# Output weights on two ring slots, and the modulation dealt out over more stages and more of it to VectorE

**Trace summary.** One profiled execution on the slowest core, in us unless ns is written; L12 is line 12 of the kernel. 1 busy time (PEld: TensorE's weight loads), 2 busy tenths in 40 slices (PEclk: granted clock), 3 DMA queues, 4 the chain that ended last, 5 costly groups with the idle time before them and its releaser, 6 DMA issues.

```text
span 2405.0 us, 31500 instructions
## 1 busy us (share of the span) xinstructions
PE 2278.3 (95%) x12427; PEld 1488.5 (62%) x12427; DVE 847.1 (35%) x1503; ACT 846.4 (35%) x1580; POOL 958.8 (40%) x763
## 2 busy tenths in 40 slices
PE   6999999999999998999999998999999999999997
PEld 5677777876777776887877775444444444444442
DVE  5455433135553424335445521221222222222223
ACT  5344444443444444444335633221211212111111
POOL 5577665885666568886454670000000000000000
PEclk9999999999999999999999998999999999999998
DMA  8677665586776564342324249999999999999996
GB/s 317 282 280 293 267 270 225 200 331 246 282 291 269 225 254 143 140 175 106 108 106 175 95 187 413 425 427 427 429 428 428 429 429 428 428 430 428 428 427 247
DMA packets 60812, 716.63 MB, mean 298 GB/s; under 512 B 11024, under 2 KB 11632, under 8 KB 17184
## 3 DMA queue, kind: packets, MB, share of 16 engines
q1 hardware_dynamic: 58800, 712.25, 72.7%
q10 hardware_dynamic: 1904, 2.86, 0.3%
HBM read 710.85 MB, written 4.24 MB: 297 GB/s over the span
## 4 chain that ended last, share of the span: by engine, by line
issue 40%; PE 16%; DVE 2%; ACT 1%; DMA 1%; DVEq 0%; POOLq 0%; POOL 0%; ACTq 0%
PE bank L387 5%; PE bank L441 2%; PE bank L397 2%; PE bank L451 1%; DMA weight_ring<-in_w_in_dram 1%; ACT w_hi_parts L2533 1%; PE bank L538 0%; PE bank L644 0%; PE bank L546 0%; PE bank L543 0%; PE bank L490 0%; PE bank L492 0%; PE bank L373 0%; PE bank L483 0%; DVE weight_ring L1187 0%
## 5 line engine op out<-in xcount | busy, mean ns | idle before, releaser
L2207 POOL TENSOR_TENSOR weight_ring_parts<-weight_ring,w_hi_parts 128x512 fp32r<-128x512 f32 (+2 forms) x736 | 932.5, 1299 | 453.1 <-ACT w_hi_parts L2533 451.4
L2533 ACT ACTIVATE w_hi_parts<-weight_ring 128x1024 fp32r<-128x1024 f32 (+2 forms) x368 | 376.3, 1041 | 429.2 <-PE bank L2295 170.9
L1542 POOL TENSOR_TENSOR rms_out<-rms_in,minus_half 128x2 f32<-128x2 f32 x2 | 1.4, 697 | 966.2 <-DVE rms_in L1888 953.2
L1625 PE MATMUL bank<-weight_ring,qk_t 128*64 128x512 f32 x1024 | 230.6, 606 | 15.8 <-DMA weight_ring<-in_expert_w_up_dram 15.8
L2284 PE MATMUL bank<-w_hi_parts,h_t_parts 128*128 128x512 f32 (+1 forms) x768 | 214.7, 403 | 2.2 <-ACT w_hi_parts L2533 2.2
L2284 PE MATMUL bank<-w_hi_parts,x_res_parts 128*128 128x512 f32 (+1 forms) x768 | 198.6, 382 | 0.0
L2295 PE MATMUL bank<-weight_ring_parts,h_t_parts 128*128 128x512 f32 (+1 forms) x768 | 193.3, 380 | 0.0
L1625 PEld LDWEIGHTS bank<-weight_ring,qk_t 128*64 128x64 f32 x1024 | 77.9, 140 | 165.5 <-issue 165.5
L2284 PEld LDWEIGHTS bank<-w_hi_parts,h_t_parts 128*128 128x128 f32 x768 | 133.6, 190 | 47.0 <-issue 19.8
L2284 PEld LDWEIGHTS bank<-w_hi_parts,x_res_parts 128*128 128x128 f32 x768 | 140.6, 189 | 29.7
L2295 PEld LDWEIGHTS bank<-weight_ring_parts,h_t_parts 128*128 128x128 f32 x768 | 139.8, 188 | 28.5
(11 more groups left out here) (478 smaller groups left out, 3429.4 us busy)
## 6 DMA issues: line engine op xcount, KB each, us to landing
weight_ring<-in_w_in_dram SPq DMA_DIRECT2D x64, 2048.0 KB, 8.1
weight_ring<-in_ada_w_dram SPq DMA_DIRECT2D x48, 2048.0 KB, 12.4
weight_ring<-in_expert_w_gate_dram SPq DMA_DIRECT2D x32, 2048.0 KB, 26.9
weight_ring<-in_expert_w_up_dram SPq DMA_DIRECT2D x32, 2048.0 KB, 18.3
weight_ring<-in_expert_w_down_dram SPq DMA_DIRECT2D x32, 2048.0 KB, 24.0
weight_ring<-in_w_out_dram SPq DMA_DIRECT2D x24, 2048.0 KB, 8.5
proj<-in_expert_w_gate_dram SPq DMA_DIRECT2D x16, 2048.0 KB, 26.8
proj<-in_expert_w_up_dram SPq DMA_DIRECT2D x16, 2048.0 KB, 16.1
```

The lines of the kernel that those rows point to most:

```text
L1625: last = mm(bank[side][s, :], m.xg[:, 8 * j + k, s], weights(hu + e, 8)[:, k, :], start=j == 0 and k == 0, stop=j == 1 and k == 7)
L2207: last = nc.gpsimd.tensor_tensor(weights(split, True)[:, at], weights(split, False)[:, at], rounded(split)[:, at].bitcast(f32), ALU.subtract)
L2533: A_(rounded(split), weights(split, False), ACT.Copy).then_inc(w_hi_ready, 1)
```

**Timings so far.**

| | before |
|---|---|
| time, median of 3 runs | 2400.09 us (2399.78 to 2400.22) |
| profiled execution, its span | 2405.0 us |
| TensorE busy | 2278.3 us, 95% |
| VectorE busy | 847.1 us, 35% |
| mean granted TensorE clock | 0.984 |
| layers | up to about 905 us of the span |
| loads of the modulation's weights | 48 of 2 MB |

**Computes.**

```python
for l in range(2):                                   # the "layers"
    proj = rmsnorm(x, norm_g[l]) @ w_in[l]           # 2048 x 5824
    y = three_kinds_of_attention(proj) * silu(gates) # 256 x 2048
    x = x + y @ w_out[l]                             # 2048 x 2048
x = rmsnorm(x, final_norm)

mod = silu(c) @ ada_w + ada_b                        # 2048 x 12288, one row
sh1, sc1, g1, sh2, sc2, g2 = split(mod, 6)
h = rmsnorm(x) * (1 + sc1) + sh1
x = x + g1 * hybrid_mixer(h)
x = x + g2 * mixture_of_experts(rmsnorm(x) * (1 + sc2) + sh2)
out = rmsnorm(x, final_norm_g)
```

**Patch.** The output weights' halves alternate between slots 0 and 1, and the modulation's weights keep slots 2 and 3 in the late stages too. Twelve units a layer are dealt to other stages: stages 7, 9, 11 and 12 of the first layer and 7, 11, 12 and 15 of the second have none, and stages 13 to 15 (13 and 14 in the second) get one each. Units that VectorE sums go from 10 to 15, and units on TensorE from 14 to 9. In stages 12 to 15 the list of loads is `SPREAD`. In the second block the first load of input weights is listed ahead of the constants.

```diff
-BY_VECTOR = ((0, 2, 4, 5, 6), (1, 2, 4, 5, 6))
+MOD_STAGES = ((0, 1, 2, 3, 4, 5, 6, 8, 10, 13, 14, 15), (0, 1, 2, 3, 4, 5, 6, 8, 9, 10, 13, 14))
+BY_VECTOR = ((0, 2, 4, 5, 6, 13, 14, 15), (1, 2, 4, 5, 6, 13, 14))
+LATE_FOLD = ({14: 3, 15: 2}, {14: 3, 15: 4})
+SPREAD = ((("o", 0), ("o", 1), ("a", 13, 0), ("a", 13, 1), ("o", 2), ("o", 3), ("a", 14, 0), ("o", 4), ("a", 14, 1), ("o", 5),
+           ("a", 15, 0), ("o", 6), ("a", 15, 1), ("o", 7)))
...
-                    keys.append((("w", l, s, j), n % 2, ("piece", l * NPC + FIRST[s] + 4 * j + 4)))
-                for j in (0, 1):
-                    keys.append((("a", l, s, j), 2 + j, ("ada", l * 24 + 2 * s + j + 1)))
-            for h in range(8):
-                keys.append((("o", l, h), h % RING, ("piece", l * NPC + FIRST[12] + 4 * h + 4)))
+                    keys.append((("w", l, s, j), (n + l + 1) % 2, ("piece", l * NPC + FIRST[s] + 4 * j + 4)))
+                for j in (0, 1) if s in MOD_STAGES[l] else ():
+                    keys.append((("a", l, s, j), 2 + j, ("ada", 2 * nth_mod(l, s) + j + 1)))
+            for kind, *at in SPREAD:
+                if kind == "o":
+                    keys.append((("o", l, at[0]), (at[0] + l + 1) % 2, ("piece", l * NPC + FIRST[12] + 4 * at[0] + 4)))
+                elif at[0] in MOD_STAGES[l]:
+                    keys.append((("a", l, *at), 2 + at[1], ("ada", 2 * nth_mod(l, at[0]) + at[1] + 1)))
...
@@ VectorE, behind the tasks of stage 13; mods(l, p, to) does multiply-adds up to number `to` of 16
+            mod_at.k = 0
+            mods(l, 13, 7)
...
             add_x(l, 0)
+            mods(l, 13, MODS)
             add_x(l, 1)
-            for n in (0, 1):
-                x_remainder(l + 1, n) if l < LAYERS - 1 else scaled(n)
+            next_x(0)
+            mod_at.k = 0
+            mods(l, 14, 3)
+            add_row(l, 13)
+            next_x(1)
+            mods(l, 14, MODS - 1)
             add_x(l, 2)
-            x_remainder(l + 1, 2) if l < LAYERS - 1 else scaled(2)
+            mods(l, 14, MODS)
+            if l < LAYERS - 1:
+                mod_at.k = 0
+                mods(l, 15, 1)
+                add_row(l, 14)
+                mods(l, 15, 7)
+                next_x(2)
+                mods(l, 15, MODS)
+            else:
+                next_x(2)
+                add_row(l, 14)
```

More of the change, by code:

```diff
@@ L93, with nth_mod @@
 MODS = 16
-BY_VECTOR = ((0, 2, 4, 5, 6), (1, 2, 4, 5, 6))
+MOD_STAGES = ((0, 1, 2, 3, 4, 5, 6, 8, 10, 13, 14, 15), (0, 1, 2, 3, 4, 5, 6, 8, 9, 10, 13, 14))
+BY_VECTOR = ((0, 2, 4, 5, 6, 13, 14, 15), (1, 2, 4, 5, 6, 13, 14))
 FOLD_AT = {0: 1, 1: 1, 2: 1, 3: 1, 4: 1, 5: 1}
+LATE_FOLD = ({14: 3, 15: 2}, {14: 3, 15: 4})
+SPREAD = ((("o", 0), ("o", 1), ("a", 13, 0), ("a", 13, 1), ("o", 2), ("o", 3), ("a", 14, 0), ("o", 4), ("a", 14, 1), ("o", 5),
+           ("a", 15, 0), ("o", 6), ("a", 15, 1), ("o", 7)))
+def nth_mod(l, s):
+    return l * 12 + MOD_STAGES[l].index(s)
 MOD_AT = {4: {("mla_rope", 0, 0): 4, ("mla_rope", 0, 1): 9, "end": 16}, 5: {("soft", "M0", 0): 2, ("soft", "M0", 1): 5, ("soft", "M1", 0): 9, "end": 16},
@@ L291, in second_sync, with half @@
     a, ring = m.a, m.ring
+    w, wo = a["w_in_2"][0], a["w_out_2"][0]
+    def half(key, src, width):
+        if HALVES.free[key][0] == "piece":
+            sp.wait_ge(m.pc_used, HALVES.free[key][1])
+        i = HALVES.slot[key]
+        sp.dma_start(ring[:, i, 0:8 * width], src).then_inc(m.w_in[i], 16)
     sp.wait_ge(m.o_used, LAYERS * PER["o"] + 1)
+    sp.dma_start(m.fn_late, a["final_norm"][D // 2:D].rearrange("(a n) -> a n", a=1).partition_broadcast(P)).then_inc(m.fn_in, 16)
+    half(("w2", 0, 0), w[ORDER2[0], 0], U)
     sp.wait_ge(m.mod_out, 16 * 24)
-    sp.dma_start(m.fn_late, a["final_norm"][D // 2:D].rearrange("(a n) -> a n", a=1).partition_broadcast(P)).then_inc(m.fn_in, 16)
     lev = m.cb[:, :, :].rearrange("p k n -> p (k n)")
@@ L305, in second_sync @@
         sp.dma_start(dst, src).then_inc(m.cst2_in, 16)
[L306 to L312, removed]
     for p, u in enumerate(ORDER2):
         hi = min((u + 1) * U, N_IN)
-        for j in (0, 1):
+        for j in (0, 1) if p else (1,):
             half(("w2", p, j), w[u, j] if u < 10 else a["w_in_2_rest"][j], hi - u * U)
@@ L2154, in _ @@
                 _, _, s, j = key
-                half(key, a["ada_w_2"][0, l * 12 + s, j])
+                half(key, a["ada_w_2"][0, nth_mod(l, s), j])
                 if s == 0 and j == 1:
@@ L2326, in ada @@
                 pe.wait_ge(half_ready, 1)
-            if p not in BY_VECTOR[l]:
+            if p in MOD_STAGES[l] and p not in BY_VECTOR[l]:
                 pe.wait_ge(td_copied, td.now())
@@ L2337, in ada @@
                 td.next()
-            elif p not in FOLD_AT:
+            elif p in MOD_STAGES[l] and p not in FOLD_AT:
                 fold(l, p)
@@ L2343, in fold @@
             pe.wait_ge(td_copied, td.now())
-            pe.wait_ge(ada_used, 24 * l + 2 * p + 2)
+            pe.wait_ge(ada_used, 2 * nth_mod(l, p) + 2)
             nc.tensor.matmul(psTD[0:1, :], half[:, 0:1], ada_sum, start=True, stop=True).then_inc(row_summed, 1)
@@ L2485, in _ @@
                 if u == 0:
+                    later += [(1, lambda: fold(l - 1, 15))] if l and 15 in MOD_STAGES[l - 1] else []
                     later += [((X_AT[3][1] if l else 0), lambda n=n: x_chunk(l, n)) for n in range(4) if n == 3 or not l]
@@ L2502, in _ @@
                         later.append((X_AT[n][1], lambda n=n: x_chunk(l + 1, n)))
+                if u in LATE_FOLD[l]:
+                    later = sorted(later + [(LATE_FOLD[l][u], lambda: fold(l, u - 1))], key=lambda x: x[0])
                 unit(l, u, later, out_free)
@@ L2637, in task, with load_b @@
                         A_(y_pair(j, "hi"), psTA[:, :], ACT.Copy).then_inc(y_hi_ready, 1)
-        def load_b(l, p):
-            act.dma_start(ada_b[:, :], a["ada_b_2"][0:1, (l * 12 + p) * U:(l * 12 + p + 1) * U]).then_inc(row_b, 16)
+        def load_b(n):
+            act.dma_start(ada_b[:, :], a["ada_b_2"][0:1, n * U:(n + 1) * U]).then_inc(row_b, 16)
         def store_row(l, p):
[L2645 to L2648, removed]
+            n = nth_mod(l, p)
+            act.wait_ge(row_ready, n + 1)
+            act.dma_start(mod[0:1, n * U:(n + 1) * U], ada_row[:, :]).then_inc(mod_out, 16)
+            if n + 1 < LAYERS * 12:
+                load_b(n + 1)
         def last_squares(n):
@@ L2680, in _ @@
                 A_(cosT[:, :, :], dist[:, 1, 0:64].rearrange("p (t n) -> p t n", t=TT), ACT.Sin).then_inc(setup_a, 1)
-                load_b(0, 0)
+                load_b(0)
             else:
@@ L2686, in _ @@
                 x_rounded(l, 3)
+                store_row(l - 1, 15)
             act.wait_ge(lam_in, l + 1)
@@ L2703, in _ @@
                 split_to(q + sum_place(p) + AHEAD)
-                store_row(l, p)
+                if p in MOD_STAGES[l]:
+                    store_row(l, p)
             out = l < LAYERS - 1
@@ L2716, in _ @@
                     x_rounded(l + 1, n)
+                store_row(l, 13)
                 split_to(q + FIRST[15] + AHEAD)
@@ L2720, in _ @@
                 x_rounded(l + 1, 2)
+                store_row(l, 14)
             else:
@@ L2725, in _ @@
                 last_squares(1)
+                split_to(q + FIRST[14] + 3 + AHEAD)
+                store_row(l, 13)
                 split_to(q + FIRST[15] + AHEAD)
                 last_squares(2)
+                split_to(q + FIRST[15] + 4 + AHEAD)
+                store_row(l, 14)
         split_to(LAYERS * NPC + AHEAD)
@@ L2941, in mods @@
         def mods(l, p, to):
-            acc = psO[:, :] if p < 6 else bank[2 * ((sums(p) + 1) % 2)][:, :]
+            acc = psO[:, :] if p < 6 or p > 12 else bank[2 * ((sums(p) + 1) % 2)][:, :]
             while mod_at.k < to:
                 k = mod_at.k
-                n = 24 * l + 2 * p
-                if k == 0 and p >= 6:
+                n = 2 * nth_mod(l, p)
+                if k == 0 and 6 <= p < 12:
                     dve.wait_ge(pj_copied, 16 * l + sums(p))
@@ L2968, in add_row @@
         def add_row(l, p):
-            n = l * 12 + p
+            n = nth_mod(l, p)
             dve.wait_ge(row_b, 16 * (n + 1))
@@ L2980, in add_row @@
             else:
-                dve.wait_ge(row_summed, l * len(BY_VECTOR[0]) + sum(x < p for x in BY_VECTOR[l]) + 1)
+                dve.wait_ge(row_summed, sum(len(x) for x in BY_VECTOR[:l]) + BY_VECTOR[l].index(p) + 1)
                 V.scalar_tensor_tensor(ada_row[:, :], psTD[0:1, :], -2.0, ada_b[:, :], ALU.mult, ALU.add).then_inc(td_copied, 1)
@@ L3021, in _ @@
                 add_x(l - 1, 3)
+                add_row(l - 1, 15)
                 x_remainder(l, 3)
@@ L3058, in _ @@
                     mods(l, p, MODS)
-                add_row(l, p)
+                if p in MOD_STAGES[l]:
+                    add_row(l, p)
                 mod_at.k, mod_at.table = 0, MOD_AT.get(p + 1, {})
@@ L3075, in _ @@
```

(11 more changed lines are left out.)

**Forecast.** It took TensorE's instructions to bound the layers and loads at about 428 GB/s the experts. About 30 us of waits against 13 saved made 17 us slower: 2417 us, 2403 to 2430 for 8 in 10, slower at 0.80.

**After the run.** The edit cost 1.5% of the run time.

The changed kernel took 2436.07 us (median of 4 runs, 2434.68 to 2436.48), against 2399.94 us for the kernel before on the same chip: 1.0146 times as long, 95% interval 1.0134 to 1.0158, or 36.1 us slower. The profiled execution of the changed kernel has a span of 2434.5 us. That of the kernel before (2405.0) was about 5 us longer than its timed median, and the part behind the layers lasted between 1447 and 1456 us in the seven profiles. It was longest, 1456.2 and 1455.9 us, in the two kernels whose second block does not list its first load of input weights ahead of the constants; whether that part of the change gave back a few microseconds is not shown, since no run changed it alone. The profiles are therefore compared over the layers alone: the last stage ended at 948.8 us before and at 985.8 us after.

What follows compares the result with a forecast made beforehand.

Steps and rivals of the forecast that it cites:

- about 6 us at stage 14 of the first layer: Output half 4, issued behind unit 14's first half, lands near 447 to 448.5 us, wanted before 442: about 6 us wait.
- 10 at stage 15: First layer: output half 6, held behind unit 14's multiply-add 8, lands near 475 us, wanted by 465: about 10 us.
- 6 in the middle of stage 15: First layer: output half 7 waits for unit 14's last multiply-add, lands at 17 us into the stage, wanted at 11.
- 6 at stage 14 of the second layer: The second layer repeats only the first layer's first wait, for an output half at stage 14: 6 us.
- 11.5 to 13.4: Landing time of an output half with another 2 MB load on the queue; a lone load takes 8.5 us.
- The change saves 5 x 2.6, about 13 us: In the layers, five modulation units leave TensorE at 3.6 us each, replaced by folds of 1.0 us each.
- TensorE is busy without gaps and its instructions set the pace: Premise for the layers: what they win or lose reaches the end, since the load-bound experts behind simply start earlier or later.
- perhaps 2 us of tight loads: Second layer: a possible further loss of 2 us, on top of its repeated 6 us wait.

**Why the prediction was wrong.**

The direction and the place were right, and the size was off by half: 17 us slower was forecast, within 2403 to 2430, and 36.1 us was measured.

**The main cause of the slowdown, shown.** SyncE issues loads in the order of one list and stands still at a load whose slot is not free. In stages 13 to 15 each output half stood behind a modulation half that had to wait for VectorE's multiply-adds, and TensorE ran dry. With nothing changed but the order, output halves first, the kernel took 2408.63 us in place of 2436.07: 27.4 us of the 36.1. TensorE's waits for rounded weights fell from 32.1 to 2.7 us with it. Of these 27.4 us, 11.7 went when the modulation loads were cut to an eighth of their size at the same places in the list, which is the transfer of the data ahead; the other 15.7 came back only with the order, which is mostly the list standing still (33.7 us at one place).

**The forecast waits came; that their sum fits is in part luck.** The prediction worked out each wait from VectorE's schedule: about 6 us at stage 14 of the first layer, 10 at stage 15, 6 in the middle of stage 15, 6 at stage 14 of the second layer and 2 more, 30 in all. The trace shows 8.8, 11.2, none, and 7.0, with small ones 27.9 us for the late stages of both layers. The first was longer than forecast because the two loads behind each other took 14.2 us and not 11.5 to 13.4, and because the rounding between load and matmul (1.2 us) was left out. The wait in the middle of stage 15 did not come. The last multiply-add of unit 14, for which the load of output half 7 stood in the list, ended at 479.2 us, 5 us behind the end of stage 14's work, as forecast; but stage 15 had not begun, because it waited until 485.4 us for half 6. The two waits overlapped, and the prediction had added them.

**The step that failed: "The change saves 5 x 2.6, about 13 us".** It rests on the premise that TensorE is busy without gaps and its instructions set the pace. TensorE's work did shrink so (50.6 to 32.5 us of units, against some 5 us of added folds). But the five units of 3.5 us, 17.5 us in all, were taken from the first 13 stages, and these gained only 9.0 us: in either layer stage 13 came 4.5 us sooner than before (in the second layer counted from stage 1, so that stage 0 is left for the sum below). Of these 9.0 us, 8.1 were gained in the two stages 12. With some 4 us of folds added in stages 14 and 15, 5 us were saved and not 13.

For three of the five units the time was no saving. Stages 7 and 9 of the first layer and 7 of the second got 10.4 us shorter in all, and the stages behind them (8, 10 and 8) longer by 5.6, 4.9 and 5.6 us, 16.1 in all. The unit had stood at the end of a stage, where it also gave the next stage's second load, which is issued when the stage before has used up the slot, 3.5 us more to land. Without it stage 8 of the first layer began at 250.5 in place of 253.5, but its second load was issued at 250.5 (250.0 before) and rounded at 258.3 (258.5 before). SyncE's issue and ScalarE's rounding, the kernel before first and the changed one below it:

```profile
250.05 0.33 SPq L2143 DMA_DIRECT2D weight_ring<-in_w_in_dram  x1
258.49 1.06 ACT L2533 ACTIVATE w_hi_parts<-weight_ring 128x1024 fp32r<-128x1024 f32 x1 [4.62 <-DMA weight_ring<-in_w_in_dram]
259.46 0.58 ACT L2539 ACTIVATE p_t<-bank 128x512 f32<-128x512 f32 x1
```

```profile
250.46 0.33 SPq L2158 DMA_DIRECT2D weight_ring<-in_w_in_dram  x1
258.33 1.06 ACT L2551 ACTIVATE w_hi_parts<-weight_ring 128x1024 fp32r<-128x1024 f32 x1 [4.04 <-DMA weight_ring<-in_w_in_dram]
259.30 0.58 ACT L2557 ACTIVATE p_t<-bank 128x512 f32<-128x512 f32 x1
```

ScalarE, which works in order, had the attention's copy (`p_t`) behind that rounding, so the copy came no sooner either. TensorE, which had no wait in this stage before, now waited for it and for VectorE's work behind it:

```profile
PE bank L2384 <- DVE p_buf L2904: 2.1, 1, 2.1
PE bank L2401 <- ACT p_t L2557: 1.5, 1, 1.5
```

Two runs show it. With the output halves first, 7 us of useless matmuls at the ends of the two stages 7 made the kernel no slower (2405.14 against 2408.63 us). With that copy ahead of the late rounding, the output halves first too, it took 2394.26 us, 14.4 less, and the first 13 stages gained 26.7 us in place of 11.4. So the time of the units was there to be had, but not by taking work off TensorE alone.

The two units of stage 11 were a saving, 7.5 us, and stage 12 behind them gave 8.1 us more, which the prediction had not named. In the kernel before, VectorE stood there 6.4 us on a small load for the row of unit 11 and then added that row up, ahead of a step of the attention that TensorE waited for (2.3 and 2.2 us, with a mean granted clock of 0.76 from 390 to 397 us). In the changed kernel stage 11 has no unit, the step comes at 387.6 in place of 391.9 us, and TensorE has no such wait. VectorE in the first layer, before and changed:

```profile
388.86 0.68 DVE L2976 TENSOR_TENSOR ada_part<-bank,ada_part 1x512 f32<-1x512 f32 x1 [6.44 <-DMA ada_part<-in_ada_b_dram]
...
391.87 0.69 DVE L2879 SCALAR_TENSOR_TENSOR p_buf<-dist_masked,bank 128x512 f32<-128x512 f32 x1 [0.17 <-DVE ada_part L2979]
```

```profile
387.64 0.69 DVE L2906 SCALAR_TENSOR_TENSOR p_buf<-dist_masked,bank 128x512 f32<-128x512 f32 x1 [1.39 <-PE bank L2386]
```

This reading of stage 12 is taken from the traces; no run changed the adding of the row alone.

**What the prediction left out: the clock.** It counted a wait at its length. After each long wait TensorE went on at the lower of its two clock levels: the mean granted clock of the changed kernel was 0.55, 0.52 and 0.59 in the stretches behind the three longest waits.

```profile
446.00:453.00 7.00, 6.55 (x21) 5.48 (x22) 0.94 (x3) 6.05 (x12) 6.62 (x6) 0.55 1.01 431
485.00:490.00 5.00, 4.57 (x11) 3.63 (x12) 0.00 (x0) 4.35 (x8) 4.64 (x4) 0.52 1.01 430
932.00:938.00 6.00, 5.23 (x14) 4.20 (x15) 0.00 (x0) 4.69 (x8) 5.30 (x5) 0.59 1.01 431
```

These rows give a stretch, its length, the busy time (and instructions) of TensorE, of its weight loads, VectorE, ScalarE and GpSimd, then the granted clock, the share of the DMA engines and GB/s. Taking the busy time of TensorE times what is missing of the clock, 6.55 x 0.45 + 4.57 x 0.48 + 5.23 x 0.41, the estimate is 7.3 us of work lost on top of the waits.

**The sum that would have been right**, by the trace of the layers: 27.9 us of waits, 7.3 of clock, about 4 of folds in stages 14 and 15, and 4.4 at stage 0 of the second layer, less 9.0 gained: 34.6 of the 36.9 us. Against the forecast, 8 us less were saved, and 7.3 us of clock and 4.4 us at stage 0 came on top, while the waits were 2 us shorter. Of the rest, 1.2 us are waits for GpSimd at the end of the layers (3.6 in place of 2.4); the other 1.1 are not assigned. Of the 4.4 us, 1.0 is a fold that now lies in that stage and 2.2 a wait for rounded weights. The two slots are the likely cause, which is argued: in the kernel before with the two slots alone the same stage got 5.2 us longer. The prediction had "perhaps 2 us of tight loads", which it counted among the waits. Alone the two slots cost 12.7 us by the timed runs (2413.27 against 2400.55) and 5.7 us by the trace of the layers; the difference between these two figures is not explained.

**What to carry to other kernels.**

A list of loads that one engine issues in order is a queue with a head: a load with an early release must not stand behind one that waits for a slower engine, and the gap between two issues in the trace, not the time from issue to landing, showed here when it did. Work taken off the engine that sets the pace is a saving only if the next load, and what stands behind that load on other engines, can come sooner too; look for what keeps its time when the stage begins earlier. Waits forecast one by one may overlap, and are then not to be added. A wait on TensorE costs more than its length, since the stretch behind it ran at about half the clock here.

**What the runs showed of the hardware.**

Behind waits of 7 to 11 us the granted clock was low for some microseconds of full work, 0.52 to 0.59 over 5 to 7 us, and back at 1.00 from 457 to 474 us: the first four matmuls behind the wait, at 446.45 us, took 2.04 us as a group, where groups of four took 1.17 to 1.28 us behind short interruptions in the kernel before. Stages 8 and 10, whose waits were only 2 to 4 us long, showed it too: the mean granted clock was 0.66 from 270 to 275, 0.57 from 325 to 333 and 0.66 from 759 to 764 us. The Trainium skill, "TensorE: Matmul & The Clock Gate", Part 1, says that the array's clock is halved after idle time and that activity releases it; the trace agrees, with groups of 2.04 us behind the wait and of 1.07 us from 453.82 us on.

Two loads on one queue came one behind the other: with 2 MB issued at 430.68 and 2 MB at 431.05 us, the second could be rounded at 445.25, 14.2 us after its issue, while the core's DMA engines moved 426 GB/s from 437 to 447 us. With 256 KB in place of the first 2 MB it could be rounded 11.0 us after its issue, 3.2 us less; the same pair of loads for stage 15 took 12.2 and 8.0 us. The Trainium skill, "DMA: Bandwidth & Descriptors", section "Queues, rings and completion order", says that each load engine takes its descriptors in ring order, which fits this.
